# Hyena layer as an up projection in three rounded products and a convolution over one job list of eight banks

**Profiler page.** One profiled execution on the slowest core, in us unless ns is written; L12 is line 12 of the kernel. 1 busy time (PEld: TensorE's weight loads), 2 busy tenths in 40 slices (PEclk: granted clock), 3 DMA queues, 4 the chain that ended last, 5 costly groups with the idle time before them and its releaser, 6 DMA issues. The chain is left out here.

```text
span 4386.5 us, 47794 instructions
## 1 busy us (share of the span) xinstructions
PE 3857.9 (88%) x18109; PEld 2715.0 (62%) x18109; DVE 1440.3 (33%) x2293; ACT 897.4 (20%) x1422; POOL 307.5 (7%) x278
## 2 busy tenths in 40 slices
PE   8798999993999999999997486899699959999995
PEld 2577888871776776777676355567466734444442
DVE  3124455535333433433342543223311241111112
ACT  2323333322212212121121243111211120000000
POOL 0400000000000000000000000222210000000001
PEclk9899999995999999999998687999899979999997
DMA  9100000102000000000003400101211118888885
GB/s 337 48 10 26 16 6 11 63 20 96 5 26 26 1 27 26 21 6 26 26 0 120 158 26 0 44 19 57 58 44 53 39 60 347 337 330 339 329 338 219
DMA packets 160410, 410.13 MB, mean 93 GB/s; under 512 B 14345, under 2 KB 97399, under 8 KB 147703
## 3 DMA queue, kind: packets, MB, share of 16 engines
q1 hardware_dynamic: 147244, 361.93, 22.5%
q0 software_dynamic: 8064, 29.36, 1.9%
q10 hardware_dynamic: 4972, 16.90, 0.9%
HBM read 347.35 MB, written 58.72 MB: 93 GB/s over the span
## 5 line engine op out<-in xcount | busy, mean ns | idle before, releaser
L1612 PE MATMUL hyena_up<-aT,ring 128*128 128x512 f32 x1024 | 466.4, 611 | 67.6 <-DMA ring<-in_hy_w_in 61.8
L1612 PEld LDWEIGHTS hyena_up<-aT,ring 128*128 128x128 f32 x1024 | 197.0, 197 | 298.5 <-issue 298.5
L1589 DVE COPY ring<-hyena_bank 128x512 f32<-128x512 f32 x192 | 131.9, 691 | 310.7 <-PE hyena_bank L1654 116.8
L2193 PE MATMUL hgrn_proj<-xT,ring 128*128 128x512 f32 x384 | 168.5, 597 | 8.2 <-DMA ring<-in_w_in 8.2
L3023 DVE TENSOR_TENSOR moe_h<-moe_gate,moe_up 128x512 f32<-128x512 f32 x32 | 22.0, 689 | 420.1 <-PE moe_up L2934 420.1
L1116 PE MATMUL mla_scores<-ring,mla_v 128*128 128x128 f32 x1280 | 153.8, 275 | 3.7 <-DVE ring L1019 3.7
L1116 PEld LDWEIGHTS mla_scores<-ring,mla_v 128*128 128x128 f32 x1280 | 148.0, 192 | 4.7 <-DVE ring L1019 4.7
L1516 ACT ACTIVATE ring<-hyena_bank 128x512 f32<-128x512 f32 x192 | 115.9, 603 | 165.1 <-PE hyena_bank L1654 60.4
L2193 PEld LDWEIGHTS hgrn_proj<-xT,ring 128*128 128x128 f32 x384 | 72.7, 192 | 95.5 <-issue 95.5
L1633 PE MATMUL hyena_bank<-ring,hyena_fwd 128*128 128x128 f32 x1088 | 126.6, 276 | 0.3
L1633 PEld LDWEIGHTS hyena_bank<-ring,hyena_fwd 128*128 128x128 f32 x1088 | 124.0, 192 | 2.2 <-DVE hyena_conv L1562 1.8
(11 more groups left out here) (548 smaller groups left out, 7535.0 us busy)
## 6 DMA issues: line engine op xcount, KB each, us to landing
ring<-in_w_gate_experts SPq DMA_DIRECT2D x16, 2048.0 KB
ring<-in_w_up_experts SPq DMA_DIRECT2D x16, 2048.0 KB, 17.3
ring<-in_w_down_experts SPq DMA_DIRECT2D x16, 2048.0 KB
aT<-in_w_gate_experts SPq DMA_DIRECT2D x16, 2048.0 KB, 12.7
aT<-in_w_up_experts SPq DMA_DIRECT2D x16, 2048.0 KB, 17.2
moe_w_spare<-in_w_down_experts SPq DMA_DIRECT2D x16, 2048.0 KB, 9.2
ring<-in_ada_w SPq DMA_DIRECT2D x12, 2048.0 KB, 9.4
ring<-in_hy_w_in SPq DMA_DIRECT2D x32, 512.0 KB, 6.7
```

The lines of the kernel that those rows point to most:

```text
L1589: ins = dve.tensor_copy(*copy_out(name, k, ps))
L1612: mm = pe.matmul(up[j % 2][:, cols], w_in[:, k, j, :], m.aT[:, k, cols], start=(k == 0), stop=(k == KT - 1))
L2193: mm = pe.matmul(bank[:, :], w[:, KINDS.index(n), kt, :], m.aT[:, kt, half * BANK:(half + 1) * BANK], start=(kt == 0), stop=(kt == KT - 1))
```

**Starting point.**

| what | value |
|---|---|
| median of three runs | 4383.99 us |
| span of the profiled execution | 4386.5 us |
| hy_in, from SyncE's first to the next stage's first instruction | 77.7 us |
| hyena, until TensorE's first product | 21.3 us |
| hyena, the 8 turns and the end | 1224.1 us |
| hy_out, until TensorE's first product | 12.4 us |
| TensorE matmuls busy, whole span | 3857.9 us (88%) |
| VectorE, ScalarE, GpSimd busy | 1440.3, 897.4, 307.5 us |

**Task.**

```python
u, gate = jnp.split(t @ w_in, [(HY_ORDER + 1) * HY_WIDTH], axis=-1)   # w_in is 1024 x 4096
u = depthwise_conv(u, conv_w, conv_b)                                 # 3 taps
v, *gates = jnp.split(u, HY_ORDER + 1, axis=-1)
z = v
for o in range(HY_ORDER):                                             # 2 orders
    z = gates[o] * (fft_long_conv(z, spec[:, o]) + z * bias[o])
return (z * jax.nn.silu(gate)) @ w_out
```

**Patch.** The two stages are cut anew. `hyena_up` does the norm, the MLP and the whole up projection; `hyena_convolve` does only the filters and the convolution.

In `hyena_up` the weights come in 8 chunks of 512 columns through the ring of three slots, the first two loaded already in mla_out. ScalarE rounds weights and activations, GpSimd subtracts, and TensorE makes 32 tiles of 128 channels x 1024 tokens, each in 2 x 8 x 3 fp32r products. The first two tiles run together, k by k, as the operands become ready. Behind tiles 2 to 13 stands one of the 12 MLP steps (3 layers x 4 parts of 512 positions). Each tile passes through the short convolution or the Silu and is written to HBM (`u_spill`). The lags are now stored by tile (`lags_high`, `lags_rest`), so that a weight load reads 128 adjacent elements and not every 16th.

In `hyena_convolve` the turns are written out, without a hardware loop, as one list of jobs over all turns and eight banks. K makes both orders at once with 256 columns in three fp32r products. The table `fwd` has 128 columns per frequency: a job of S2f holds real and imaginary part on the two halves of the partitions, and ScalarE and VectorE each copy one of them twice, to the upper and the lower half. The filter jobs of the next order or turn stand between the jobs of the z chain. v, x1, x2 and the gate come back from `u_spill`; the last result stays in SBUF, in `aT`. `prepare_lags` for the next turn stands on ScalarE ahead of the copy of S1z job 3. hy_out's weights are loaded before it begins, and it reads the residual from `x_spill`.

The diff, cut to its core:

```diff
+        m.up_chunks = [m.ring.plan((slot_cols(512), weight_cols(a["hy_w_in"][0], 512 * j, 512 * j + 512))) for j in range(8)]
+        m.prefetch = lambda sp: m.ring.send(sp, m.up_chunks[1])
...
+                sp.dma_start(m.x_spill.rearrange("f p t -> p f t"), m.xT[:, :, :]).then_inc(s_spill, 16)
                 sp.dma_start(pos[:, :], a["hy_pos"]).then_inc(s_in, 16)
...
+                ring.send(sp, chunks[2])
+                for i, (n, quad, j, ct) in enumerate(tiles):
+                    if quad == QUADS - 1 and n + 3 < len(chunks):
+                        ring.send(sp, chunks[n + 3])
+                    freed(sp, i)
+                    sp.dma_start(m.u_spill[ct, j], conv[i % 3]).then_inc(s_stored[i % 3], 16)
...
+                def round_weights(n, lo, hi):
+                    act.wait_ge(*ring.landed_at(chunks[n]))
+                    if n >= 2:
+
+                        act.wait_ge(ring.used, chunks[n - 2] + 1)
+                    for p in range(lo, hi):
+                        cols = slice(p * BANK, (p + 1) * BANK)
+                        act.activation(m.rounded(w_high[n % 2][:, cols]), whole(n)[:, cols], ACT.Copy).then_inc(s_w_high, 1)
...
                 norm.square(act, n_x, lambda f: m.xT[:, f, :])
+                round_weights(0, 0, 5)
...
+                round_weights(0, 5, PIECES)
...
+                act.wait_ge(s_spill, 16)
...
+                    for dst in (m.rounded(m.xT[:, f, :]), m.aT[:, f, :]):
+                        act.activation(dst, m.aT[:, f, :], ACT.Identity, bias=m.ada[:, 1, f, 0:1]).then_inc(s_high, 1)
...
+                def rest_of_weights(n):
+                    for p in range(PIECES):
+                        cols = slice(p * BANK, (p + 1) * BANK)
+                        pool.wait_ge(s_w_high, PIECES * n + p + 1)
+                        pool.tensor_tensor(m.rounded(whole(n)[:, cols]), whole(n)[:, cols], m.rounded(w_high[n % 2][:, cols]),
+                                           ALU.subtract).then_inc(s_w_rest, 1)
...
+                rest_of_weights(0)
+                for f in range(KT):
+                    pool.wait_ge(s_high, 2 * f + 2)
+                    pool.tensor_tensor(m.rounded(m.aT[:, f, :]), m.aT[:, f, :], m.rounded(m.xT[:, f, :]), ALU.subtract).then_inc(s_ready, 1)
+                for n in range(1, len(chunks)):
+                    rest_of_weights(n)
...
+                def k_tile(i, h, k):
+                    n, quad = tiles[i][0:2]
+                    cols = slice(k * BANK + quad * P, k * BANK + quad * P + P)
+                    w = (w_high[n % 2][:, cols], whole(n)[:, cols])
+                    x = [t[:, k, h * BANK:(h + 1) * BANK] for t in (m.xT, m.aT)]
+                    for p, (left, right) in enumerate(((w[0], x[0]), (w[0], x[1]), (w[1], x[0]))):
+                        mm = pe.matmul(up[i % 2][:, h * BANK:(h + 1) * BANK], m.rounded(left), m.rounded(right),
+                                       start=(k == 0 and p == 0), stop=(k == KT - 1 and p == 2))
+                    return mm
...
+                for k in range(KT):
+                    pe.wait_ge(s_ready, k + 1)
+                    pe.wait_ge(s_w_rest, k + 1)
+                    for i in range(2):
+                        for h in range(2):
+                            mm = k_tile(i, h, k)
+                            if k == KT - 1:
+                                mm.then_inc(s_up, 1)
+                for i in range(2, TILES):
+                    n, quad = tiles[i][0:2]
+                    freed(pe, i - 2)
+                    if quad == 0:
+                        pe.wait_ge(s_w_rest, PIECES * (n + 1))
+                    for h in range(2):
+                        for k in range(KT):
+                            mm = k_tile(i, h, k)
+                        mm.then_inc(s_up, 1)
+                    if quad == QUADS - 1:
+                        pe.wait_ge(s_up, 2 * i + 2)
+                        pe.sem_inc(ring.used, 1)
+                    if 0 <= i - FIRST < len(mlp):
+                        hidden(i - FIRST)
...
+    SIZES = dict(K=8, S1f=4, Tf=4, S2f=5, Tz=2, S1z=4, T2z=4, S2z=5, S3=4, Tv=4, S4=2)
+    BANKS = 8
...
+    def __init__(self):
+        self.jobs = []
...
+        def steps(name, ct, o, ks=None):
+            for k in ks if ks is not None else range(self.SIZES[name]):
+                self.jobs.append((name, ct, o, k))
+
+        def filters(ct, o):
+            for name in ("S1f", "Tf", "S2f"):
+                steps(name, ct, o)
+
+        steps("K", 0, 0)
+        filters(0, 0)
+        for ct in range(KT):
+            steps("Tz", ct, 0)
+            steps("S1f", ct, 1, (0, 1))
+            steps("S1z", ct, 0)
+            steps("S1f", ct, 1, (2, 3))
+            steps("T2z", ct, 0)
+            steps("Tf", ct, 1, (0,))
+            steps("S2z", ct, 0)
+            steps("Tf", ct, 1, (1, 2))
+            steps("S3", ct, 0, (1, 2, 3, 0))
+            steps("Tf", ct, 1, (3,))
+            steps("S2f", ct, 1, (0,))
+            steps("Tv", ct, 0)
+            steps("S2f", ct, 1, (1,))
+            steps("S4", ct, 0)
+            steps("S2f", ct, 1, (2, 3, 4))
+            more = ct + 1 < KT
+            steps("Tz", ct, 1)
+            steps("K", ct + 1, 0, (0, 1, 2) if more else ())
+            steps("S1z", ct, 1)
+            steps("K", ct + 1, 0, (3, 4, 5) if more else ())
+            steps("T2z", ct, 1)
+            steps("K", ct + 1, 0, (6, 7) if more else ())
+            steps("S2z", ct, 1)
+            steps("S1f", ct + 1, 0, (0, 1) if more else ())
+            steps("S3", ct, 1, (1, 2))
+            steps("S1f", ct + 1, 0, (2, 3) if more else ())
+            steps("S3", ct, 1, (3, 0))
+            steps("Tf", ct + 1, 0, None if more else ())
+            steps("Tv", ct, 1)
+            steps("S2f", ct + 1, 0, (0, 1) if more else ())
+            steps("S4", ct, 1)
+            steps("S2f", ct + 1, 0, (2, 3, 4) if more else ())
+        self.at = {job: n for n, job in enumerate(self.jobs)}
+        self.act, self.dve = [0], [0]
+        for job in self.jobs:
...
+        name, _, _, k = job
+        return name in ("S2f", "S1f", "S1z", "S3") or (name in ("Tf", "Tz", "T2z", "Tv") and k % 2 == 0)
+
+    def by_dve(self, job):
+        return job[0] == "S2f" or not self.by_act(job)
...
+                def lag_weights(ct):
+                    if ct:
+
+                        sp.wait_ge(s_job, sched.last("K", ct - 1, 0) + 1)
                     for d in range(2):
-                        sp.dma_start(w_lag[d * HID:(d + 1) * HID, :, :], lag[:, :, d, bass.ds(ct * P, P)]).then_inc(s_lagw, 16)
-
...
+                        sp.dma_start(w_lag[d * HID:(d + 1) * HID, :].rearrange("h (o c) -> h o c", o=ORDER),
+                                     lag[:, :, d, ct * P:(ct + 1) * P]).then_inc(s_lagw, 16)
+                    if ct:
+
+                        sp.wait_ge(s_exp_in, ct)
+                    sp.dma_start(deltas[:, :], a["hy_deltas"][0, ct * P:(ct + 1) * P].partition_broadcast(P)).then_inc(s_delta, 16)
...
+                table("negt")
+                lag_weights(0)
+                table("one_k")
+                sp.dma_start(v_in[:, 0, :], m.u_spill[0, 0]).then_inc(s_v[0], 16)
+                for name in ("fwd", "one_z", "back", "last"):
...
+                sp.dma_start(x_in[:, 0, :], m.u_spill[0, 1]).then_inc(s_x[0], 16)
+                for j in (1, 2):
+                    sp.dma_start(x_in[:, j, :], m.u_spill[0, j + 1]).then_inc(s_x[j], 16)
+                for ct in range(KT - 1):
+                    lag_weights(ct + 1)
+                    if ct:
+
+                        sp.wait_ge(s_dve, done("S4", ct - 1, 1, 1))
+                    sp.dma_start(v_in[:, (ct + 1) % 2, :], m.u_spill[ct + 1, 0]).then_inc(s_v[(ct + 1) % 2], 16)
...
+                    sp.wait_ge(s_dve, done("S4", ct, 0, 1))
+                    sp.dma_start(x_in[:, 0, :], m.u_spill[ct + 1, 1]).then_inc(s_x[0], 16)
+
+                    sp.wait_ge(s_dve, done("S4", ct, 1, 1))
+                    for j in (1, 2):
+                        sp.dma_start(x_in[:, j, :], m.u_spill[ct + 1, j + 1]).then_inc(s_x[j], 16)
...
+                sp.wait_ge(s_job, sched.last("S2f", KT - 1, 1) + 1)
+                m.prefetch(sp)
...
+                def prepare_lags(ct):
+                    act.wait_ge(s_lagw, 32 * (ct + 1))
+                    if ct:
+
+                        act.wait_ge(s_job, sched.last("K", ct - 1, 0) + 1)
+                    act.activation(m.rounded(w_lag_high[:, :]), w_lag[:, :], ACT.Copy).then_inc(s_w_high, 1)
                     act.wait_ge(s_exp_in, ct + 1)
                     act.activation(decay, decay, ACT.Exp).then_inc(s_decay, 1)
...
+                    name, ct, o, k = job
+                    if name == "S1z" and o == 0 and k == 3 and ct + 1 < KT:
+                        prepare_lags(ct + 1)
+                    if not sched.by_act(job):
+                        continue
+                    act.wait_ge(s_job, n + 1)
```

(88 more changed lines are left out.)

549 lines of the change are left out of this document (270 added, 279 removed).

**After the run.** The edit saved 5.8% of the run time.

The changed kernel takes 4129.45 us (median of four runs, 4124.61 to 4137.26) against 4384.33 us: ratio 0.9421, 95% interval 0.9408 to 0.9434. The forecast was 4137 us. Its profiled execution has a span of 4135.5 us; from the start of the first stage to hy_out's first product it takes 1083.9 us, where the forecast had 1087.3 and the kernel before 1335.5.

The account below looks back on a forecast made before the run. TensorE was taken to set the turns' pace. Up projection 399, head 27, turns 646, handoffs 12 and hy_out 3.3 made 1087.3 against 1335.5 us, -248: 4137 us, range 4100 to 4180, with rivals 1, 2 and the S2f bound 4055 to 4240.

Parts of the forecast that it names:

- Up projection: hyena_up: 1536 rounded products at 0.2273 us, 349 us, plus start 32, MLP 10, slow clock 2.4, end 5.5: 399 us.
- Turns: Convolution turns 1 to 6: 69.8 us of TensorE work, 9.8 idle, 0.9 before Tz, 2.4 for the clock: 83 us each.
- turn 0: First convolution turn: filter weights are early, the chain of 7.8 us leaves a wait of 5.9: 79 us.
- the chain of 7.8 us: Before T2z of order 0: rounding, subtraction, decay, exponential and S1z copy follow late lag weights, 7.8 us with handoffs.
- Handoffs: Between short jobs in the turns: 12 us in all over the eight turns.
- rival 1: Turns: chain steps wait for copies that U steps covered before, +11.5 us a turn, 4229 us; chance 0.22.
- Rival 2: Turns: the hold is short, VectorE nearly idle at turn's end, clock up; a turn is 76, 4082 us; chance 0.20.
- Rival 3: Turns: brief TensorE stops keep the clock at 0.50, work near 140 us a turn, 4617 us, slower than before; chance 0.04.
- Turn 7 and hy_out: Last turn, without next filters, 69 us, plus hy_out's start to its first product, 3.3 us.
- head: Start of the convolution: weights, rounding, decay and exponential 15 us, multiplications 6, rest of S1f, Tf and S2f 6: 27 us.
- The sum: From first stage to hy_out's first product: 399 + 27 + 646 + 12 + 3.3 = 1087.3 us against 1335.5, -248.

Follow-up runs that it names:

- the best version: Changed kernel plus weights early, Tz before S2f's last three jobs, norm sums first, and the exponential before S3's first copy: 4054.87 us, ratio 0.9243.
- without cover: Changed kernel with each z chain in one piece and the filter jobs behind it: 4218.42 us in one run.

**Why the prediction was right, and where its steps were not.**

- **Up projection**, 399 against 417.3: the mechanism right, the size 18 short. The first large product came 35.0 us into the stage (I had 32): the parameters came when I said, 16, but from the norm's total to the spread's end it took 12.7 us and not 9.8. From first to last product it took 377.6 us, where I had 349 + 10 + 2.4 = 361.4: a product went in 0.230 us and not 0.2273 (+4); an MLP step took about 1.25 us with its gaps and not 0.86 (+5); at the ends of the chunks TensorE waits 0.30 for its own last product and loses some 0.5 in all (+4); and before the third tile it waited 2.19 us for VectorE's first short convolution, with a slow clock behind it (+4). The end took 4.7 and not 5.5. The last two of the four were not in the sum at all:

```profile
1063.05 0.50 PE L1419 MATMUL hy_up_up<-xT_rounded,hy_up_w_high_rounded 128*128 128x512 f32 x1 [2.19 <-DVE hy_up_conv L1479]
...
1137.93 1.09 PE L1432 MATMUL hy_up_pre<-hy_up_hid,hy_up_wh 64*128 64x512 f32 x2 [0.30 <-PE hy_up_up L1419]
```

- **Turns**, 83 against 81.9, and turn 0 79 against 78.7: the size is right and the stated cause is half wrong. The work is right: the best version's TensorE is busy for 70.2 us of a turn at clock 1.00, where the sum had 69.8. The step that failed is the start of the chain of 7.8 us, which the forecast put where the filter weights land, 12 us behind S4's products. They landed 10.6 us behind them in turn 1; the rounding began at 12.0, behind S1z's third copy, which VectorE's backlog held up. From there to T2z it took 7.3. The weights were there first in six of seven turns, by 1.2 to 1.6 us in turns 1 to 4 and 6. That this later path ended where I had put the other is luck: the number could not tell them apart; the run with early weights did. I had put 2.0 us on the backlog and 7.8 on the late weights' chain; the trace has 2.5 and 4.4, and the slow clock for most of the rest. What the forecast said of the exponential's place is shown: moving it gave 45.6 us.
- **Handoffs**: the 12 us do not appear, and rival 1 (4229) is wrong for this kernel. The runs with four banks (+64) and without cover (+85) show that its mechanism is real and what keeps it away; part of both costs is a slower clock.
- **Rival 2** (turns of 76, 4082) has the size that the kernel takes once the exponential is moved: 75.2 a turn and 4083. The clock stays up there, as the rival says; VectorE's backlog stays too, and the waits of 2.5 us behind it.
- **Rival 3** (clock). The granted clock of the turns is 0.96. The Trainium skill's "TensorE: Matmul & The Clock Gate", section "A second HAM failure mode: psum-queue depth-cycling", has the clock swing where TensorE stops briefly between groups. The traces agree in kind: near waits of 1.6 and 4.4 us it fell to half for some microseconds, 2 to 4 us lost a turn. That section gives no size; the rival's, a whole turn at half clock, never came, with the job list running over eight banks throughout. Nor does a wait alone decide: behind the same 1.59 us before S1z the clock was at half in turn 1 and at full in turn 5 and in the run with the late exponential.
- **Turn 7 and hy_out**, 72.3 against 73.1, and the **head** 27 against 23.3: both close. In the head, GpSimd's decay product ran beside K's products, so that TensorE's first K product came before the exponential, and VectorE's first multiplication came 10.8 us into the stage, where I had 15.
- **The sum**, 1087.3 against 1083.9, is closer than its parts, and that is luck too: hyena_up was 18.3 us too short, and the turns (6.8), the head (3.7) and the handoffs (12) were together 22.5 too long. Three slips in the working change nothing in it: the S2f jobs between S4 and Tz are three, not five; 12 + 7.8 is 19.8, not about 19 (the 17.8 behind it is right); and not all of the 12.6 us beside TensorE's work in a turn before were waits, show 8.9 idle. The half-partition copies, taken at 0.63, took 0.59 on ScalarE and 0.69 on VectorE.

**What to carry to other kernels.**

An operation for the next round that needs a partner engine (here rounding, GpSimd, exponential) costs its whole round trip where it stands in the queue of an engine that also carries the chain of this round; put its second half where that engine is idle and the reader still far. Read what a wait is behind, not only when the data could come: two paths that end within 1 or 2 us of each other need a run that moves one of them. After short waits are taken away, look at the granted clock before counting them as gained; here nearly half of what the moved exponential gave was clock, and all of what the moved Tz gave was taken by it.
